# The entry and the end of the seven-product pairs of two feed-forward blocks: six plain pairs in place of four, norm weights on ScalarE, another order of VectorE, the last pair reordered

**Trace summary.** One profiled execution on the slowest core, in us unless ns is written; L12 is line 12 of the kernel. 1 busy time (PEld: TensorE's weight loads), 2 busy tenths in 40 slices (PEclk: granted clock), 3 DMA queues, 4 the chain that ended last, 5 costly groups with the idle time before them and its releaser, 6 DMA issues.

```text
span 1872.3 us, 26654 instructions
## 1 busy us (share of the span) xinstructions
PE 1813.4 (97%) x9912; PEld 1539.2 (82%) x9912; DVE 1039.6 (56%) x1679; ACT 772.8 (41%) x1246; POOL 886.7 (47%) x674
## 2 busy tenths in 40 slices
PE   9699999999999999999799999999999999999998
PEld 7599988887788667888699988888877888888887
DVE  7887766324766654245886772257655365455312
ACT  4455552222232463233555552245444444444222
POOL 4244455467666624554244464443433454444542
PEclk9799999999999999999899999999999999999999
DMA  5122233243232212322123333232112222223331
GB/s 185 51 97 103 102 106 109 85 130 107 88 96 88 96 41 78 112 91 90 56 91 114 102 106 103 85 116 90 68 68 79 90 90 101 93 97 95 95 94 53
DMA packets 55198, 175.23 MB, mean 94 GB/s; under 512 B 6400, under 2 KB 10752, under 8 KB 55088
## 3 DMA queue, kind: packets, MB, share of 16 engines
q1 hardware_dynamic: 54848, 173.37, 28.6%
q10 hardware_dynamic: 240, 0.36, 0.1%
HBM read 166.63 MB, written 2.10 MB: 90 GB/s over the span
## 4 chain that ended last, share of the span: by engine, by line
PE 85%; DVE 8%; issue 3%; ACT 3%; POOL 0%; DMA 0%; SPq 0%; ACTq 0%; DVEq 0%; POOLq 0%
PE acc L2002 20%; PE acc L2004 20%; PE acc L2003 20%; PE acc L2202 4%; PE acc L2207 4%; PE acc L2203 4%; DVE aux L1356 2%; PE acc L2107 1%; PE acc L2109 1%; PE acc L2108 1%; DVE w_lo L1365 1%; DVE comb_raw L1327 1%; DVE comb L1345 1%; ACT w_hi L878 1%; PE aux L2358 1%
## 5 line engine op out<-in xcount | busy, mean ns | idle before, releaser
L708 POOL TENSOR_TENSOR w_lo<-w_raw,w_hi 128x512 fp32r<-128x512 f32 x482 | 635.9, 1343 | 680.6 <-ACT w_hi L815 680.6
L815 ACT ACTIVATE w_hi<-w_raw 128x1024 fp32r<-128x1024 f32 (+2 forms) x241 | 245.9, 1028 | 473.3 <-PE acc L2004 401.1
L2002 PE MATMUL acc<-u_hi,w_lo 128*128 128x512 f32 x968 | 386.7, 399 | 0.2 <-DVE gcum L1876 0.2
L2004 PE MATMUL acc<-u_hi,w_hi 128*128 128x512 f32 x968 | 377.2, 390 | 0.0
L2003 PE MATMUL acc<-u_lo,w_hi 128*128 128x512 f32 x968 | 377.0, 389 | 0.0
L2202 PE MATMUL acc<-comb,w_hi 128*128 128x256 f32 x1008 | 257.2, 287 | 38.1 <-ACT tmp L888 33.1
L728 POOL TENSOR_TENSOR w_lo<-w_raw,w_hi 128x512 fp32r<-128x512 f32 x108 | 154.0, 1427 | 267.0 <-ACT w_hi L878 267.0
L2203 PE MATMUL acc<-comb,w_hi 128*128 128x256 f32 x1008 | 255.3, 285 | 0.0
L2202 PEld LDWEIGHTS acc<-comb,w_hi 128*128 128x128 f32 x1008 | 195.7, 194 | 41.5 <-ACT tmp L888 36.0
L2002 PEld LDWEIGHTS acc<-u_hi,w_lo 128*128 128x128 f32 x968 | 181.7, 188 | 46.5 <-issue 8.6
L2003 PEld LDWEIGHTS acc<-u_lo,w_hi 128*128 128x128 f32 x968 | 181.8, 188 | 38.9 <-issue 2.6
(11 more groups left out here) (382 smaller groups left out, 3269.0 us busy)
## 6 DMA issues: line engine op xcount, KB each, us to landing
w_raw<-in_w_up SPq DMA_DIRECT2D x132, 512.0 KB, 3.4
w_raw<-in_w_mix SPq DMA_DIRECT2D x67, 512.0 KB, 3.7
w_raw<-in_w_down SPq DMA_DIRECT2D x48, 512.0 KB, 3.5
w_raw<-in_w_gla SPq DMA_DIRECT2D x30, 512.0 KB, 3.2
w_raw<-in_w_down SPq DMA_DIRECT2D x24, 384.0 KB, 3.1
w_raw<-in_w_ple SPq DMA_DIRECT2D x10, 512.0 KB, 3.5
tmp<-tmp SPq DMA_DIRECT2D x36, 64.0 KB, 2.0
h<-in_xT SPq DMA_DIRECT2D x8, 256.0 KB, 6.4
```

Source lines behind the costliest of these rows:

```text
L708: ins = pool.tensor_tensor(w_lo[:, slot, part], w_raw[:, slot, part], w_hi[:, slot, part].bitcast(F32), ALU.subtract)
L815: act.activation(w_hi[:, slot, 0:width], w_raw[:, slot, 0:width], ACT.Copy).then_inc(hi_ready, 1)
L2002: pe.matmul(o, w_lo[:, slot, columns], x_hi, start=first, stop=False)
L2004: return pe.matmul(o, w_hi[:, slot, columns], x_hi, start=False, stop=last)
```

**Starting point.**

| what | value |
|---|---|
| time, median of three | 1874.21 us |
| profiled execution | 1874.09 us, span 1872.3 us, mean granted TensorE clock 0.991 |
| TensorE matmul busy | 1813.4 us (97%) |
| VectorE busy | 1039.6 us (56%) |
| ScalarE busy | 772.8 us (41%) |
| GpSimd busy | 886.7 us (47%) |
| TensorE waits for ScalarE's part copies (ACT tmp L888) at L2202 | 33.1 us in 14 waits |
| TensorE busy in 256 to 266 us, end of the pairs of the first feed-forward | 7.92 of 10 us |
| the same in 1096 to 1106 us, second feed-forward | 7.93 of 10 us |

**Task.**

```python
D_MODEL = 1024; SEQ = 512; D_FF = 2816

def rms_norm(x, g):
    xf = x.astype(jnp.float32)
    y = xf * lax.rsqrt(jnp.mean(xf * xf, axis=-1, keepdims=True) + EPS)
    return (y * g.astype(jnp.float32)).astype(x.dtype)

def swiglu(x, w_gate, w_up, w_down):
    return (jax.nn.silu(x @ w_gate) * (x @ w_up)) @ w_down

# in first_block, all float32:
h = h + 0.5 * swiglu(rms_norm(h, ffn1_norm[i]), ffn1_w_gate[i], ffn1_w_up[i], ffn1_w_down[i])
...   # attention, retention, merge
h = h + 0.5 * swiglu(rms_norm(h, ffn2_norm[i]), ffn2_w_gate[i], ffn2_w_up[i], ffn2_w_down[i])
...   # a gated projection, then a second block with a third feed-forward of its own
```

**Modification.** PLAIN goes from 4 to 6 and EARLY from 8 to 6, so that 16 pairs use seven products and no hidden tile of those is split inside the pairs. The weights of the norm are applied by ScalarE (eight activations of 128 x 512 with a scale) into the first halves of `comb_raw`, and VectorE multiplies by the inverse root in four wide operations in place of 16. The orders of VectorE and ScalarE during the plain pairs are new. In the last pair the product `s1` moves ahead of `g2` and `s3`, and the first down slab is split one step earlier.

```diff
-PLAIN = 4
-EARLY = 8
+PLAIN = 6
+EARLY = PLAIN
...
 # ScalarE
+                def apply_gain():
+
+                    for c in range(KD):
+                        q = 0 if c < QUART else 2
+                        act.activation(comb_raw[:, q:q + 4:3, c % QUART, 0, :], h[:, c, :].rearrange("p (a b) -> p a b", a=2), ACT.Copy,
+                                       scale=col(norm, c)).then_inc(gained_up, 1)
...
-                    if PLAIN <= p - 1 < EARLY:
-                        hidden_hi(p - 1, up_t[:, (p - 1) % 2, :])
+                    else:
+                        done[0] = d0
+                        split_slabs(d0 + 1)
                     left_gate(p)
...
+                if f == 0:
+                    split_slabs(n0 + 6)
+                    apply_gain()
+                    plain_gate(0)
+                else:
+                    split_slabs(n0 + 5)
+                    plain_gate(0)
+                    split_slabs(n0 + 6)
+                    apply_gain()
+                split_slabs(n0 + 7)
+                plain_gate(1)
+                split_slabs(n0 + 9)
+                for of in ("g1", "s1", "s2"):
+                    split_comb(of)
+                plain_gate(2)
+                split_slabs(n0 + 10)
+                for of in ("s3", "g2"):
+                    split_comb(of)
+                split_slabs(n0 + 11)
+                for of in ("s4", "u2"):
+                    split_comb(of)
+                plain_gate(3)
+                split_slabs(n0 + 12)
+                plain_gate(4)
+                unit_hi(PLAIN, "g1", half_hi)
+                unit_hi(PLAIN, "s2", sum_hi)
+                unit_hi(PLAIN, "g2", hi_ready)
+                unit_hi(PLAIN, "s3", sum_hi)
+                plain_gate(5)
                 for p in range(PLAIN, KF):
                     period(p)
+                copy_part(KF - 1, 3)
                 for k in range(EARLY, EARLY + 4):
                     late_hidden(k)
-                copy_part(KF - 1, 3)
-                done[0] = d0
-                act.wait_ge(q_done, q_count(f, KF - 1, "s1"))
+                act.wait_ge(q_done, q_count(f, KF - 1, "s3"))
                 split_slabs(d0 + 2)
...
 # VectorE
                 def normalize():
 
-                    for c in range(KD):
-                        lo, hi = (0, 3) if c < QUART else (2, 5)
-                        for half, q in enumerate((lo, hi)):
-                            tok = slice(half * HALF, (half + 1) * HALF)
-                            ins = dve.scalar_tensor_tensor(comb_raw[:, q, c % QUART, 1, :], h[:, c, tok], col(gain, c), rstd[:, tok],
-                                                           ALU.mult, ALU.mult)
-                        ins.then_inc(u_normed, 1)
+                    for i, q in enumerate((0, 3, 2, 5)):
+                        if i % 2 == 0:
+                            dve.wait_ge(gained_up, KD * f + (i // 2 + 1) * QUART)
+                        tok = slice(i % 2 * HALF, (i % 2 + 1) * HALF)
+                        dve.tensor_tensor(comb_raw[:, q, :, 1, :], comb_raw[:, q, :, 0, :], rstd[:, tok].unsqueeze(1).to_broadcast([P, QUART, HALF]),
+                                          ALU.mult).then_inc(u_normed, 1)
...
                 def right_up(p):
 
                     dve.wait_ge(part_copied, part_count(f, p, 3))
+                    if p == KF - 1:
+                        dve.wait_ge(q_done, q_count(f, p, "s3"))
...
-                    if PLAIN <= p - 1 < EARLY:
-                        hidden_lo(p - 1, up_t[:, (p - 1) % 2, :])
...
                 plain_pair(1)
                 normalize()
                 combine()
-                split_comb("g1")
                 plain_pair(2)
-                split_comb("s1")
-                split_comb("s2")
+                for of in ("g1", "s1", "s2"):
+                    split_comb(of)
+                plain_pair(3)
+                for of in ("s3", "g2", "s4", "u2"):
+                    split_comb(of)
                 sums_loaded(PLAIN)
                 for of in ("s3", "s1", "s2", "s4"):
                     add(PLAIN, of)
+                plain_pair(4)
                 sum_low(PLAIN, "s2")
-                split_comb("s3")
-                plain_pair(3)
                 sum_low(PLAIN, "s3")
-                for of in ("g2", "s4", "u2"):
-                    split_comb(of)
+                plain_pair(5)
...
 # TensorE: the pairs up to KF - 2 keep their order; the last one is
+                bank_a(KF - 1)
+                gate_end(KF - 2)
+                second(KF - 1)
+                up_end(KF - 2)
+                third(KF - 1)
+                bank_b(KF - 1)
+                bank_c(KF - 1)
+                gate_end(KF - 1)
+                up_end(KF - 1)
```

More of the change, by code:

```diff
@@ L338, in layer_program @@
         right_ready = sem("right_ready")
+        gained_up = sem("gained_up")
         u_normed = sem("u_normed")
@@ L534, in q_count @@
         def q_count(f, p, of):
-            return 5 * pair_no(f, p) + ("g1", "s2", "g2", "s3", "s1").index(of) + 1
+            order = ("g1", "s2", "g2", "s3", "s1") if p < KF - 1 else ("g1", "s2", "s1", "g2", "s3")
+            return 5 * pair_no(f, p) + order.index(of) + 1
         def made_count(f, p, of):
@@ L845, in root, with ffn_up @@
                 act.activation(sq[:, 1, :], aux[:, 0, :], ACT.Sqrt, bias=eps[:, 0:1], scale=1.0 / D).then_inc(root_ready, 1)
-            def ffn_up(f, name, down):
+            def ffn_up(f, name, down, norm):
                 n0, t0 = plan.first[name]
@@ L854, in hidden_hi, with plain_gate @@
                     act.activation(hid(f, k)[0], src, ACT.Copy).then_inc(prod_hi, 1)
[L856 to L859, removed]
+                def plain_gate(p):
+                    if f == 0 and p == 0:
                         act.wait_ge(first_scaled, 1)
@@ L864, in plain_pair @@
                     hidden_hi(p, up_t[:, p % 2, :])
-                    if not first:
-                        split_b()
+                def apply_gain():
[3 more added lines that the diff above has]
+                                       scale=col(norm, c)).then_inc(gained_up, 1)
                 def unit_hi(p, of, then):
@@ L949, in ffn_up @@
                 right_gate(KF - 1)
+                split_slabs(d0 + 3)
                 for k in range(EARLY + 8, KF - 1):
                     late_hidden(k)
-                split_slabs(d0 + 3)
+                split_slabs(d0 + 4)
                 late_hidden(KF - 1)
@@ L1055, in _ @@
             act.activation(small[:, 4:5], eps[:, 0:1], ACT.Silu)
-            ffn_up(0, "up1", "down1")
+            ffn_up(0, "up1", "down1", "ffn1_norm")
             act.wait_ge(hid_ready, KF)
@@ L1116, in _ @@
             root(6)
-            ffn_up(1, "up2", "down2")
+            ffn_up(1, "up2", "down2", "ffn2_norm")
             ffn_down("down2", 3, lambda m: col("ple_norm", m))
@@ L1321, in normalize @@
                 def normalize():
-                    for c in range(KD):
-                        lo, hi = (0, 3) if c < QUART else (2, 5)
-                        for half, q in enumerate((lo, hi)):
-                            tok = slice(half * HALF, (half + 1) * HALF)
-                            ins = dve.scalar_tensor_tensor(comb_raw[:, q, c % QUART, 1, :], h[:, c, tok], col(gain, c), rstd[:, tok],
-                                                           ALU.mult, ALU.mult)
-                        ins.then_inc(u_normed, 1)
+                    for i, q in enumerate((0, 3, 2, 5)):
[4 more added lines that the diff above has]
+                                          ALU.mult).then_inc(u_normed, 1)
                 def combine():
-                    dve.wait_ge(u_normed, KD * (f + 1))
+                    dve.wait_ge(u_normed, 4 * (f + 1))
                     b11, b12, b21, b22 = (raw_comb(of) for of in ("g1", "s3", "g2", "s4"))
@@ L1385, in product @@
                     dve.wait_ge(tile_freed, t0 + 2 * p + 2)
-                    to = up_t[:, p % 2, :] if p < EARLY else hid_raw[:, p - EARLY, :]
-                    dve.scalar_tensor_tensor(to, up_t[:, p % 2, :], -1.0, gate_t[:, p % 2, :], ALU.mult, ALU.mult).then_inc(prod_ready, 1)
+                    dve.scalar_tensor_tensor(hid_raw[:, p - EARLY, :], up_t[:, p % 2, :], -1.0, gate_t[:, p % 2, :], ALU.mult, ALU.mult).then_inc(prod_ready, 1)
                 def period(p):
@@ L1416, in late_hidden @@
                 def late_hidden(k):
[L1417 to L1420, removed]
+                    if k < EARLY + 4:
+                        dve.wait_ge(q_done, q_count(f, KF - 1, "s1"))
+                    elif k < EARLY + 12:
+                        dve.wait_ge(tile_done, t0 + 2 * (KF - 1) + (1 if k < EARLY + 8 else 2))
                     hidden_lo(k, hid_raw[:, k - EARLY, :])
@@ L1440, in ffn_up @@
                     add(PLAIN, of)
+                plain_pair(4)
                 sum_low(PLAIN, "s2")
-                split_comb("s3")
-                plain_pair(3)
```

(36 more changed lines are left out.)

**Effect.** The kernel now needs 1.0% less time.

The changed kernel takes 1855.41 us (median of four runs, 1854.6 to 1856.51) beside 1874.22 us of the kernel before: a ratio of 0.9899, interval 0.9882 to 0.9916, or 18.8 us less. It is faster, by half of the 37 us that were forecast, and outside the range.

A forecast was written before the change was run, and what follows sets the result against it. TensorE was taken to set the time, starving at the seven-product pairs' entries on VectorE's preparation. 42 - 3.3 - 3 + 2 gave about 38 us saved, 1836.5 us; predicted 1837 us, range 1831 to 1848.

The forecast's parts named there:

- Waits, low clock and small gaps of about 42 us: TensorE's losses around the seven-product pairs: about 24 us in the first feed-forward and 18 in the second, nearly all waiting to go.
- a price of 3.3 us for four pairs made plain: Two more plain pairs per feed-forward, each 10.9 us against 10.1 for a seven-product pair; four conversions cost 3.3 us.
- 3 us of waits left at the entries: At the entry of the seven-product pairs, 1 to 2 us of wait remain per entry, together 3.
- 2 us gained at the ends: In the reordered last pair, the third part copy is hidden; 1 us gained per end, 2 in all.
- what bounded the kernel: TensorE sets the time, but starves on VectorE's serial preparation of the combinations at the entry of the seven-product pairs.
- gaps of 0.75 us between pairs: In the pairs after the entry, about 0.75 us lost in every 11 while hidden tiles are split inside them.
- VectorE's preparation would shrink: In the norm before the entries, 8.43 us of 16 VectorE operations become four of perhaps 1.2 us.
- 2 us idle: TensorE's idle time at each end of the pairs, of which the reordered last pair was to gain 1 us.
- the slower case: ScalarE's order delays slabs of plain pairs 4 and 5 or VectorE frees banks late: about 1879 us, chance of slower 0.03.

**Why the prediction was wrong, and what of it was right.**

**What it said.** Waits, low clock and small gaps of about 42 us would go almost wholly, at a price of 3.3 us for four pairs made plain, with 3 us of waits left at the entries and 2 us gained at the ends: 38 us saved. The change saved 18.8 us.

**Right: what bounded the kernel, and the price.** TensorE starved at the entry of the seven-product pairs, and two more plain pairs cover part of VectorE's preparation. The waits at the first entry fell from 18.0 us to 8.9, at the second from 13.1 to 4.0. The gaps of 0.75 us between pairs went once no hidden tile was split inside them, as forecast: the 115 us from 110 us on are busy throughout.

**Wrong: VectorE's preparation would shrink, its wide operations taking 1.2 us each, and 3 us of waits would be left at the entries.** This is the step that failed, and the main cause of the missing gain. The 1.2 us hold where GpSimd is idle, as it mostly was during this preparation in the kernel before. In the changed kernel VectorE's operations with both inputs in SBUF were slower wherever GpSimd's weight splits, which read SBUF too, ran beside them. The two added plain pairs bring four more weight slabs through GpSimd in just this stretch, and an operation of 1024 columns takes up to 2.3 us beside it and 1.22 us without it: the four of the norm 7.9 us together, the last seven 12.5. With GpSimd's low parts of six slabs per feed-forward left out but for 8 of 1024 columns, and every wait kept, they took 4.64 and 8.1 us, and the kernel 1840.98 us in place of 1855.41. Such a kernel omits work that the products need; it prices the loss and is no remedy. The price is 14.4 us, nearly all of what the term "3 us left at the entries" was too small by: in the changed kernel's trace the entries keep 12.9 us of waits and about 5.3 us of low clock, 18.2 us together, and with GpSimd's work cut 3.9 us of waits at full clock.

The Trainium skill describes this on the page "SBUF — State Buffer", section "Who interferes with whom": a VectorE instruction with two SBUF inputs contends with a GpSimd instruction that reads SBUF, one with at most one SBUF input and outside the 2-port performance modes doesn't, and the port pair that the two share is an exclusive lock. The trace agrees on the first two: an operation with one operand in PSUM took 0.68 us in the middle of GpSimd's work, a product of the same size with both in SBUF 1.66 us in place of 0.69. Both engines slow down together (GpSimd's 512 columns about 2.2 us in place of 1.3). The runs also bear out that they take turns by whole instructions and don't share a rate. With the norm in small operations, VectorE finished just four of 256 columns beside four of GpSimd, 1.51 us each in place of 0.48, and the loss per operation was about what the wide ones lose. And eight columns on GpSimd took 0.89 us in place of 0.20 when they came amid a wide VectorE operation, ending 0.06 us behind it.

**A tempting second reading fell.** The largest wait left, 3.5 us ahead of the second product, is put down to ScalarE, whose copy stands behind the gate of the last plain pair. With the copy put ahead of that gate the wait shrank to 0.47 us and came back five products later as 3.2 us and, at the second entry, 4.2 us; the kernel took 1857.13 us, no less than the changed kernel's 1855.41. The late engine was VectorE, and an order on ScalarE can only choose who waits for it.

**Wrong: the reordered last pair would gain 2 us.** It costs. The prediction had counted that `s1` then stands right behind the previous pair's `u2` (0.99 us of wait), but missed that VectorE's four late splits now stand ahead of the sum that the last product needs (1.76 us; the splits run from 247.9 to 250.4 us, the sum right behind them). Together that is 2.75 us per end, more than the 2.08 of before; the waits for the late splits of the second end are 1.53 us on top, where one wait of 0.57 stood before. The "2 us idle" of the prediction were also misread: only 0.51 of the 2.08 us lay within the last pair, the other 1.57 were a wait for the first down slab, which its earlier split removed. So the reordering alone costs 2.2 us per end. With the last pair's old order, that sum ahead of the late splits and the slab still early, the waits within the pair are 0.52 us per end and the kernel took 1849.66 us, 5.8 us less: 3.7 by these waits, 2.2 by a shorter low clock at the entries, which the order of the last pair doesn't touch.

**The norm weights on ScalarE** were a small part at most: with the norm again on VectorE alone the kernel took 1856.86 us, 1.5 us more, of which its trace loses 1.0 before the norm begins.

**The sum, put right.** 42 us removed, less 3.3 for the plain pairs, less 18.2 left at the entries, less 2.3 lost at the ends, is 18.2 us, beside 18.8 measured. With GpSimd's work cut and the last pair in its old order together the kernel took 1836.7 us, where the forecast for the change had been 1837: the two mis-sized terms account for what was missed. What stays open is why the low clock behind the same waits was shorter in one kernel than in another. The price of the slower case, 1879 us, doesn't follow from its own terms either, as 1874.2 and 3.3 make 1877.5; nothing else rests on it.

**What to carry to other kernels.**

Before work is placed beside an engine's critical chain to hide it, look at what that work brings along on the other engines: here hiding the preparation behind more matmuls brought GpSimd's weight splits into the same stretch, and they slowed the very chain that was to be hidden. Take the price of a VectorE operation on two SBUF operands from a row in which GpSimd is as busy as it will be, not from the fastest row; here each GpSimd split of 512 columns beside it cost VectorE about 1 us, whether its own operation was wide or small. And when the trace names a wait's releaser, follow it one step back, to what the releaser itself waited for, before its order is changed.

**What the runs showed of the hardware beyond that.**

The granted clock doesn't fall at the same waits each time. In the changed kernel it stays full after the waits of 0.99 and 1.76 us at the first end, and in the run with GpSimd's work cut it is at half (1.2 of 2.4 GHz) shortly after the same two waits. The stretches, the changed kernel first:

```profile
252.00:254.00 2.00, 2.00 (x13) 1.71 (x12) 2.00 (x3) 2.00 (x5) 1.91 (x2) 1.00 0.00 0
```

```profile
242.00:244.00 2.00, 2.00 (x10) 1.90 (x9) 2.00 (x2) 2.00 (x5) 1.89 (x3) 0.50 0.00 0
```

So a few microseconds between two variants can be the clock alone: behind the same wait of 3.5 us at the entries the changed kernel ran 61 matmuls in 10 us, the one with the old last pair 70. In the kernel with both edits the mean granted clock is 1.000, and in the changed kernel 0.995.
